# Routing of each tile between the halves of the next tile's output product, and the final norm's weight loaded ahead of its rows

### Which function is being tuned?

```python
x = x + jnp.matmul(mixed, w_out[l])
h = rms_norm(x, g_ffn[l])
x = x + moe_ffn(h, w_router[l], b_router[l], w_gate_up[l], b_gate_up[l], w_down[l], b_down[l])
return rms_norm(x, g_final)

# in moe_ffn
logits = jnp.matmul(xt, w_router).astype(jnp.float32) + b_router.astype(jnp.float32)
top_logit, top_idx = lax.top_k(logits, TOP_K)
gates = jax.nn.softmax(top_logit, axis=-1)
flat_e = top_idx.reshape(-1)
order = jnp.argsort(flat_e)
```

### What does the change do?

Each tile's routing is packed into one step after its product. TensorE transposes tile i-1, forms the first half (4 of 8 contraction blocks) of tile i's last product, ranks tile i-2, forms the router's product of tile i-1, then the second half of tile i's product, then turns tile i-1's logits back. ScalarE's and VectorE's lists follow: `square` and `root` are parted, and so are `invert` and `norm`; `choose` runs one tile behind the product where it ran three behind, `seats` two behind where it ran four. In the last pass of `experts`, SyncE issues the loads of `g_final` ahead of those of `y_rows`, and ahead of the wait for the last scatter.

```diff
@@ -1225,11 +1226,13 @@
 
         @block.scalar
         def _(act):
-            def root(i):
+            def square(i):
                 act.wait_ge(taken, LAST + i + 1)
                 if i:
                     act.wait_ge(squared, i)
                 act.activation(junk[:, :], x2[:, i], ACT.Square, accum_out=stat[:, 0, i:i + 1]).then_inc(squared, 1)
+
+            def root(i):
                 act.wait_ge(squared, i + 1)
                 act.activation(stat[:, 1, i:i + 1], stat[:, 0, i:i + 1], ACT.Sqrt, bias=cst["eps"][:, :],
                                scale=1.0 / D).then_inc(rooted, 1)
@@ -1259,19 +1262,13 @@
             for n in range(O + 2, END):
                 ring.split_hi(act, n)
             for i in range(TT):
+                square(i)
+                move(i)
+                if i >= 1:
+                    exps(i - 1)
                 root(i)
-                if i >= 1:
-                    move(i - 1)
-                if i >= 2:
-                    move_low(i - 2)
-                if i >= 3:
-                    exps(i - 3)
-            move(TT - 1)
-            move_low(TT - 2)
-            exps(5)
-            move_low(TT - 1)
-            exps(6)
-            exps(7)
+                move_low(i)
+            exps(TT - 1)
 
         @block.vector
         def _(dve):
@@ -1291,10 +1288,11 @@
                 dve.tensor_tensor(out, (p_out if n == END - 1 else banks[r % RB])[:, 0:NP], out, ALU.add) \
                     .then_inc(taken, 1)
 
-            def norm(i):
+            def invert(i):
                 dve.wait_ge(rooted, i + 1)
                 dve.reciprocal(stat[:, 2, i:i + 1], stat[:, 1, i:i + 1]).then_inc(inverted, 1)
-                dve.wait_ge(inverted, i + 1)
+
+            def norm(i):
                 if i >= HT:
                     dve.wait_ge(stored[i % HT], 16 * (i // HT))
                 dve.scalar_tensor_tensor(out=ht[:, i % HT], in0=x2[:, i], scalar=stat[:, 2, i:i + 1],
@@ -1303,6 +1301,7 @@
             def choose(i):
 
                 each = [P, TOP_K, E]
+                dve.wait_ge(inverted, i + 1)
                 dve.wait_ge(logged, i + 1)
                 dve.scalar_tensor_tensor(out=logits[:, i], in0=p_logits[:, 0:E], scalar=stat[:, 2, i:i + 1], in1=br[:, :],
                                          op0=ALU.mult, op1=ALU.add).then_inc(logits_read, 1)
@@ -1360,21 +1359,19 @@
                                           ALU.subtract)
             dve.wait_ge(x_loaded[PANELS - 1], 16)
             for i in range(TT):
+                if i >= 2:
+                    seats(i - 2)
+                if i >= 1:
+                    invert(i - 1)
                 add(END - 1, i)
-                if i >= 3:
-                    choose(i - 3)
                 if i >= 1:
+                    choose(i - 1)
                     norm(i - 1)
-                if i >= 4:
-                    seats(i - 4)
-            choose(5)
-            seats(4)
+            seats(TT - 2)
+            invert(TT - 1)
+            choose(TT - 1)
             norm(TT - 1)
-            choose(6)
-            seats(5)
-            choose(7)
-            seats(6)
-            seats(7)
+            seats(TT - 1)
 
             dve.wait_ge(constant, 1)
             dve.wait_ge(counted, 1)
@@ -1474,25 +1471,24 @@
                     token_product(pe, ring, n, banks[r % RB][:, 0:NP], o_hi, o_lo, i).then_inc(ready, 1)
             pe.wait_ge(ring.lo_ready, END)
             for i in range(TT):
-                pe.wait_ge(taken, LAST + i - (3 if i == 0 else 0))
-                token_product(pe, ring, END - 1, p_out[:, 0:NP], o_hi, o_lo, i).then_inc(ready, 1)
-                if i >= 3:
-                    turn_back(i - 3)
+                if i == 0:
+                    pe.wait_ge(taken, LAST - 3)
+                else:
+                    turn(i - 1)
+                token_product(pe, ring, END - 1, p_out[:, 0:NP], o_hi, o_lo, i, kts=range(HERE), last=False)
+                if i >= 2:
+                    rank(i - 2)
                 if i >= 1:
-                    turn(i - 1)
-                if i >= 2:
-                    logit(i - 2)
-                if i >= 3:
-                    rank(i - 3)
-            turn(7)
-            turn_back(5)
-            logit(6)
-            rank(5)
-            turn_back(6)
-            logit(7)
-            turn_back(7)
-            rank(6)
-            rank(7)
+                    logit(i - 1)
+                token_product(pe, ring, END - 1, p_out[:, 0:NP], o_hi, o_lo, i, kts=range(HERE, KT), first=False) \
+                    .then_inc(ready, 1)
+                if i >= 1:
+                    turn_back(i - 1)
+            turn(TT - 1)
+            rank(TT - 2)
+            logit(TT - 1)
+            turn_back(TT - 1)
+            rank(TT - 1)
             pe.wait_ge(moved, TT)
             for j in range(TT):
                 mm = pe.matmul(turned[1][0:E, 0:1], chosen[:, j], cst["ones16"][:, 0:1], start=(j == 0),
@@ -1674,12 +1670,6 @@
                 body(t, range(MP))
             body(last, TAIL)
             hb, nb, _, _ = about(sp, held, last)
-            sp.wait_ge(signals.scattered, last + (OPEN + 1))
-            sp.sem_inc(signals.waits_met, 1)
-            sp.wait_ge(signals.s_gu, GU * nb + 4 * hb + OPEN)
-            sp.sem_inc(signals.waits_met, 1)
-            for i in range(TT):
-                sp.dma_start(y_tile(i), y_rows[i * P:(i + 1) * P, :]).then_inc(y_loaded[i], 16)
             sp.wait_ge(signals.wlo, count(last, 0))
             sp.sem_inc(signals.waits_met, 1)
             sp.wait_ge(signals.s_gu, GU * nb + 5 * hb + OPEN)
@@ -1689,6 +1679,10 @@
                 sp.dma_start(g_quarter[SPILL * quarter:SPILL * (quarter + 1), :],
                              g_final[D // NG * quarter:D // NG * (quarter + 1)].partition_broadcast(SPILL)) \
                     .then_inc(g_loaded, 16)
+            sp.wait_ge(signals.scattered, last + (OPEN + 1))
+            sp.sem_inc(signals.waits_met, 1)
+            for i in range(TT):
+                sp.dma_start(y_tile(i), y_rows[i * P:(i + 1) * P, :]).then_inc(y_loaded[i], 16)
             for i in range(TT):
                 sp.wait_ge(normed, i + 1)
                 sp.dma_start(out[i * P:(i + 1) * P, :], y_tile(i)).then_inc(stored, 16)
```

### What does the profiler show before the change?

The page is one execution under the profiler, slowest core; times in us unless marked ns, Lnnn a source line. Parts: engine busy times, 40 slices in busy tenths (PEclk is TensorE's granted clock), DMA queues, the critical chain, the costliest instruction groups (busy, mean ns, idle before and its releaser), DMA issues.

```text
span 2581.6 us, 41878 instructions
## 1 busy us (share of the span) xinstructions
PE 2472.0 (96%) x14427; PEld 1981.0 (77%) x14428; DVE 1505.8 (58%) x1485; ACT 1219.6 (47%) x1239; POOL 325.0 (13%) x379
## 2 busy tenths in 40 slices
PE   7999999999999989975999999999999999999995
PEld 6987777898888878964788777777777886778774
DVE  4311333332333234354689876888876997778886
ACT  5422444221112021053577665666655775667664
POOL 0000000000000000042111212121121121212110
PEclk9999999999999999997999999999999999999997
DMA  4133233324422222456789987898977997889987
GB/s 128 34 43 56 70 66 71 65 50 45 54 48 70 100 77 86 149 198 222 256 319 382 372 295 257 320 381 289 366 241 271 377 380 270 312 306 360 383 283 267
DMA packets 262270, 536.68 MB, mean 208 GB/s; under 512 B 28937, under 2 KB 79881, under 8 KB 261105
## 3 DMA queue, kind: packets, MB, share of 16 engines
q1 hardware_dynamic: 241168, 488.96, 57.0%
q0 software_dynamic: 21024, 46.65, 6.7%
HBM read 492.92 MB, written 42.63 MB: 207 GB/s over the span
## 4 chain that ended last, share of the span: by engine, by line
PE 51%; DVE 1%; DMA 1%; issue 0%; SPq 0%; ACT 0%; POOL 0%; ACTq 0%; POOLq 0%; DVEq 0%
PE m_y L2149 5%; PE m_gate L2149 5%; PE m_gate L2153 4%; PE m_gate L2151 4%; PE m_lin L2149 4%; PE m_lin L2153 4%; PE m_lin L2151 4%; PE m_y L2151 4%; PE m_y L2153 4%; PE m_spill L2191 4%; PE m_turn L2203 2%; PE m_turn L2141 1%; PE m_gate L2159 1%; PE m_y L2159 1%; PE m_spill L2187 1%; PE m_lin L2159 1%
## 5 line engine op out<-in xcount | busy, mean ns | idle before, releaser
L1964 DVE TENSOR_TENSOR m_w_lo<-raw,m_w_hi 128x2048 fp32r<-128x2048 f32 x384 | 874.6, 2289 | 254.7 <-ACT m_w_hi L1838 251.3
L1838 ACT CAST m_w_hi<-raw 128x2048 fp32r<-128x2048 f32 x384 | 733.3, 1911 | 447.4 <-PE m_lin L2153 252.8
L106 PE MATMUL c_bank<-h_hi_r,ring_hi 128*128 128x512 f32 x640 | 251.8, 393 | 0.9 <-PEq L381 0.9
L108 PE MATMUL c_bank<-h_lo_r,ring_hi 128*128 128x512 f32 x640 | 249.5, 390 | 0.0
L109 PE MATMUL c_bank<-h_hi_r,ring_raw_r 128*128 128x512 f32 x640 | 249.2, 389 | 0.0
L147 ACT CAST ring_hi<-ring_raw 128x2048 fp32r<-128x2048 f32 x43 | 82.1, 1908 | 279.5 <-DMA ring_raw<-in_w_in 127.5
L2149 PE MATMUL m_gate<-m_w_hi,m_x_hi 128*128 128x512 f32 x512 | 210.2, 411 | 0.0
L2149 PE MATMUL m_y<-m_w_hi,m_a_hi 128*128 128x512 f32 x512 | 205.2, 401 | 1.5 <-DVE m_a_lo L2016 1.5
L2153 PE MATMUL m_gate<-m_w_hi,m_x_lo 128*128 128x512 f32 x512 | 201.6, 394 | 0.0
L2149 PE MATMUL m_lin<-m_w_hi,m_x_hi 128*128 128x512 f32 x512 | 200.7, 392 | 0.0
L2151 PE MATMUL m_gate<-m_w_lo,m_x_hi 128*128 128x512 f32 x512 | 200.7, 392 | 0.0
(11 more groups left out here) (334 smaller groups left out, 4534.5 us busy)
## 6 DMA issues: line engine op xcount, KB each, us to landing
raw<-in_w_gate_up SPq DMA_DIRECT2D x512, 512.0 KB, 11.9
raw<-in_w_down SPq DMA_DIRECT2D x256, 512.0 KB, 12.4
ring_raw<-in_w_in SPq DMA_DIRECT2D x31, 1024.0 KB, 9.2
gates<-work POOLq DMA_DIRECT2D x32, 256.0 KB, 2.7
work<-gates SPq DMA_DIRECT2D x8, 1024.0 KB, 7.0
v<-in_x SPq DMA_DIRECT2D x8, 512.0 KB, 9.6
ring_raw<-in_w_branch_b SPq DMA_DIRECT2D x4, 1024.0 KB, 5.2
ring_raw<-in_w_branch_a SPq DMA_DIRECT2D x4, 1024.0 KB, 5.1
```

The lines of the kernel that those rows point to most:

```text
L106: pe.matmul(out, left_hi(k), right_hi(k), start=first and k == kts[0], stop=False, skip_group_check=True)
L108: pe.matmul(out, left_hi(k), right_lo(k), start=False, stop=False, skip_group_check=True)
L1838: act.copy(w_hi[:, p % WS].rearrange("p k b n -> p (k b n)"), raw[:, raw_slot(m)].rearrange("p k b n -> p (k b n)")).then_inc(signals.whi, 1)
L1964: dve.tensor_tensor(w_lo[:, p % WS].rearrange("p k b n -> p (k b n)"), raw[:, raw_slot(m)].rearrange("p k b n -> p (k b n)"), f32(w_hi[:, ...
```

### How fast was the old version?

| what | before |
|---|---|
| time, median of 3 | 2582.87 us |
| the profiled execution's own time | 2583.37 us |
| its span | 2581.6 us |
| TensorE busy | 2472.0 us (96%) |
| VectorE busy | 1505.8 us (58%) |
| ScalarE busy | 1219.6 us (47%) |
| GpSimd busy | 325.0 us (13%) |
| mean granted TensorE clock | 0.984 |

### Did it help?

The edit hardly moved the run time (-0.45%).

The changed kernel takes 2571.25 us (median of 5 runs, 2569.63 to 2572.76), the kernel before 2582.87 us (5 runs, 2582.14 to 2584.07): a ratio of 0.9955 with a 95% interval of 0.9944 to 0.9966, so 11.6 us or 0.45% faster. The forecast was 2565.3 us in a range of 2561 to 2571. The direction held; the gain was 17.6 us on paper and two thirds of that on the chip, and the time lies just outside the range.

The account below looks back on a forecast made before the run. The prediction took two stretches as not bound by TensorE: routing's end, set by GpSimd's scatters, and the final norm, where VectorE waited for g_final. Sum: 2582.9 - 9.1 - 8.5 = 2565.3 us, range 2561 to 2571.

Parts of the forecast that it names:

- GpSimd set the end of routing: End of routing: GpSimd's scatters, 5.05 us a tile, run without a gap from tile 3; earlier places free them despite 6.6 us steps.
- The prediction's rival: Routing: TensorE at half clock, 6 us more in each of seven steps, scatters 32 us late, about 2606 us; slower 0.03.
- 9.1 us saved: End of routing: the last scatter starts at about 1159.6 instead of 1168.74, and the waiting expert loop gains 9.1 us.
- I count 8.5 us of the last store's landing: Final norm: g_final loaded earlier starts norms 9 us sooner; with stores queued behind loads of y, 8.5 us gained.
- the loop moves as a whole: Expert loop: it is all TensorE and shifts as a whole with its start.
- The hoped-for microsecond or two: Before the experts: TensorE's shorter idle may give a microsecond or two, not counted in the sum.

### Why was the prediction wrong?

**The main cause of the outcome.** Two waits were taken off the path of a kernel that is otherwise bound by TensorE. In routing the scatters of the eight tiles were queued up on GpSimd behind places that came late; in the final norm VectorE stood 10.23 us for the norm's weight, which was loaded behind 4 MB of other rows. Measured side by side, the kernel before took 2582.11 us, with only routing changed 2575.87, with only the loads exchanged 2578.00, with both 2570.01 (the three changed kernels also bound the registers that they load in the expert loop, which cost nothing that shows against 2571.25 without it). So each part gives 4 to 6 us and neither needs the other. The forecast was 6 us too low because both parts brought the last transfer forward by as much as forecast and its landing then took longer: 3.4 us more in routing, where it met 2 MB of weight loads, and 3.0 us more at the end, where stores met the loads of y.

**Right: GpSimd set the end of routing, and a longer step per tile doesn't by itself lengthen it.** The prediction read that the scatters, 5.05 us a tile, ran without a gap from tile 3 on, and that earlier places would free the end though the products got slower. It gave 6.6 us a tile and the last scatter 61.0 us behind the first add; measured were 6.61 and 60.75, against 70.16 before. One detail was off without effect on the time: tile 7's scatters were to follow tile 6's without a gap, and waited 0.50 us for their places. TensorE was not granted less clock there: it is 1.00, the level of 2.4 GHz, from 1098 to 1155, as the windows of the changed kernel show (columns: us, busy time of TensorE, its loads, VectorE, ScalarE, GpSimd; clock, DMA share, GB/s):

```profile
1098.00:1146.00 48.00, 45.10 (x375) 41.23 (x373) 26.79 (x100) 36.81 (x60) 24.92 (x22) 1.00 0.52 188
...
1140.00:1150.00 10.00, 8.89 (x83) 7.99 (x81) 6.95 (x24) 8.73 (x16) 7.59 (x6) 1.00 0.33 119
1150.00:1155.00 5.00, 1.11 (x19) 0.66 (x17) 3.40 (x14) 3.16 (x6) 3.37 (x4) 1.00 0.53 194
...
1160.00:1165.00 5.00, 0.09 (x1) 0.00 (x0) 1.04 (x6) 0.00 (x0) 0.96 (x1) 0.50 0.91 340
```

The prediction's rival, a time of 2606 us, had half that clock in routing as its condition and fell with it.

**Wrong, first step: "9.1 us saved" was carried from the issue of the last scatter to the start of the experts.** The prediction had no term for the landing of that scatter, which left it at the 1.43 us that GpSimd waited before. It became 4.86. So of 9.4 us that the issue gained against the first add, 5.9 reached the expert loop. The last row above shows what ran meanwhile: while GpSimd waits, the DMA engines are 0.91 busy at 340 GB/s. In the kernel before, that traffic was over by 1160, and around the last scatter, at 1168.74, the engines were all but idle:

```profile
1155.00:1160.00 5.00, 1.35 (x3) 0.60 (x3) 3.39 (x20) 0.00 (x0) 3.78 (x5) 0.50 0.73 269
...
1165.00:1170.00 5.00, 0.00 (x0) 0.00 (x0) 0.00 (x0) 0.00 (x0) 3.79 (x4) 0.50 0.03 4
```

The traffic is 2 MB of expert weights, which SyncE issues behind the store of the last tile's normed rows. First the kernel before, then the one after; the 2 MB are the first four of the issues that each row merges:

```profile
1149.03 39.40 SPq L2318 DMA_DIRECT2D raw<-in_w_gate_up  x12
```

```profile
1155.36 26.99 SPq L2312 DMA_DIRECT2D raw<-in_w_gate_up  x12
```

They go out 6.3 us later than before, since they hang on the last tile's add: the store ahead of them follows it by 9.4 to 9.5 us in both kernels, and the longer steps move the add from 1139.15 to 1145.61. The prediction had that shift of the add and didn't follow it to the weights. The last scatter meanwhile comes 8.6 us earlier: the two moved toward each other and met. With the weights held until the scatters had landed, the wait was 1.42 us at the same spacing of the scatters; with them issued 5.6 us sooner it was 2.54. This settles the cause. The Trainium skill, page "DMA: Bandwidth & Descriptors", section "Issuing engines are not separate DMA queues", says that DMAs started by different engines run on the same 16 DMA engines and interleave. The trace agrees: the scatters come from GpSimd and the weights from SyncE, and the wait for the landing of one is 3.4 us longer beside the other.

**Wrong, second step: "I count 8.5 us of the last store's landing".** The norms did start 9.0 us earlier against the last split of the activations (VectorE's last work for the expert loop), and the last store was issued 8.8 us earlier (24.71 us behind that split before, 15.88 after). But it then needed 6.16 us to land instead of 3.11, and 5.8 us of the 8.8 were left. The prediction said that the stores would queue behind the loads of y and took half a microsecond off for it; the term was 3 us. (It also had the norms follow ScalarE at 1.36 us each; they ran at VectorE's own 1.4, before and after, which changes little.) Windows, first before, then after:

```profile
2563.00:2570.00 7.00, 0.00 (x0) 0.00 (x0) 6.86 (x11) 1.45 (x3) 0.00 (x0) 0.50 0.77 305
```

```profile
2534.00:2540.00 6.00, 4.35 (x21) 3.15 (x19) 4.53 (x5) 1.20 (x2) 1.57 (x2) 1.00 0.74 238
2540.00:2545.00 5.00, 4.75 (x14) 3.80 (x15) 3.65 (x10) 4.91 (x11) 0.00 (x0) 0.66 1.02 401
2545.00:2550.00 5.00, 2.58 (x12) 1.78 (x10) 4.78 (x8) 4.07 (x10) 0.00 (x0) 1.00 1.01 351
2550.00:2555.00 5.00, 0.00 (x0) 0.00 (x0) 4.89 (x9) 4.00 (x9) 0.00 (x0) 0.63 1.03 418
2555.00:2560.00 5.00, 0.00 (x0) 0.00 (x0) 1.29 (x2) 0.00 (x0) 0.00 (x0) 0.50 0.81 329
```

Before, VectorE paced the stores and the DMA engines had room: 305 GB/s, 0.77 busy. After, loads and stores overlap and the engines are full at up to 418 GB/s. By the rates in these windows about 7.3 MB had been moved by 2555, when the last store is issued, and 1.6 MB followed until 2560. A sum of bytes could have given warning: the eight loads of y and the eight stores are 8.4 MB, and at 411 GB/s, the most that the kernel before reached in its last windows, they take 20.4 us by estimate. The last store is issued 21.3 us after the first load of y (2555.3 - 2534.0). That leaves 0.9 us for a slow start and for the gather of the last rows in between. Storing only half of every row took 3.1 us off the kernel, and the last store landed after 2.02 us instead of 5.85.

**Right: the loop moves as a whole.** It took 1363.0 us before and 1362.5 after. The hoped-for microsecond or two from TensorE's shorter idle was at most that half, and even the half is in doubt: the loop took 1363.0 us where only the loads were exchanged and 1362.8 to 1363.1 in five kernels with the changed routing.

**Left open.** With the weights issued 5.6 us sooner 1.1 us of the longer wait remained. The store of the last normed rows ran in the same full stretch; alone, with the weights held back, it left the wait at 1.42 us, but how much of the 1.1 is the weights' tail and how much that store queued behind them wasn't taken apart. Nor is it known why the loads exchanged alone gave 4.1 us by the medians and 6.4 in the stage of the one profiled execution.

### What carries over to other kernels?

When a change moves the issue of the last transfer, the landing is a term of its own: look at what else will be on the DMA engines at the new time, not at the old, and add up the bytes from the first load to the last store against the highest rate that the trace has shown. A load that one semaphore gates but that nothing needs soon (here 2 MB of weights behind a store of normed rows) should be placed for where its traffic does least harm; moving it only pays if there is room where it goes. Here 5.6 us earlier shortened routing by 2.4 us, and holding it until the scatters had landed by 0.7. A small operand that gates many steps, such as a norm's weight, goes ahead of the large ones as soon as its buffer is free.

### What did the runs show of the hardware?

- A scatter of 128 rows of 40 bytes from GpSimd landed so that its waiter went on 1.42 to 1.43 us after its record ended when no other traffic ran, and 4.6 to 4.9 us after it beside 2 MB of loads that SyncE issued from 4.7 us ahead of it on.
- The last output store of 512 KB took 2.64 to 3.11 us on the chain where the eight were issued every 1.6 us on average with no loads in flight, and 5.00 to 6.16 us where they overlapped the loads of y at up to 418 GB/s; a store of 256 KB in the same place took 2.02 us.
- ScalarE reloaded its table of functions 17 times in routing instead of 11, 1.28 us each. Those 8 us cost the products nothing: ScalarE was still idle 1.0 to 1.2 us ahead of the square of each tile from the third on. Behind the last product they did stand on the way: TensorE waited 1.43 us for a copy of the last tile that ScalarE made behind two of them.
- TensorE's clock stood at half (0.50, the level of 1.2 GHz) through the wait ahead of the expert loop in both kernels. A product of 128x512 went from 0.63 to 0.40 us, its duration at 1.00, 11.1 us after TensorE's first work there before, and 9.1 us after it in the changed kernel.
